# Attention of layer 1: row sums turned and divided out after the values product, bias and maximum in one VectorE operation, turned probabilities copied by two engines

## The diff under test

The bias operation and the maximum become one operation (`tensor_tensor_reduce`) that writes the negated score and its row minimum; the scale of the queries takes the sign and the slope in, and the exponential runs with scale -1. The probabilities stay undivided. POOL spreads the row sums of a step over a 128x128 tile, PE transposes that tile, DVE inverts the block's 512 columns from PSUM, and DVE multiplies the values product by them. The turned probabilities of head 0 are still copied by ACT, those of head 1 now by DVE. The low part of the split moves from DVE to POOL. Three wide normalising operations over 2048 columns become twelve over 512.

```diff
...
...
@@ -947,25 +957,34 @@
             def turned(n):
                 i, rows, wdt = rows_of(n)
                 for p in range(2):
-                    pe.wait_ge(at_n, 2 * n + p + 1)
+                    pe.wait_ge(at_p, 2 * n + p + 1)
                     if n >= 1:
-                        pe.wait_ge(at_pt, 2 * (n - 1) + p + 1)
+                        pe.wait_ge(at_pt[p], n)
                     for s in range(i + 1):
                         mm = pe.transpose(bank[4 + p][:, s * P:(s + 1) * P],
                                           ZB[n % NZ][:, p, s * P:(s + 1) * P], IDENT)
                     mm.then_inc(at_t, 1)
 
             def values(b):
-                pe.wait_ge(at_pt, 2 * TT * (b + 1))
-                if b >= 2:
-                    pe.wait_ge(mix_lo, KT + b - 1)
+                if b >= 1:
+                    pe.wait_ge(at_pv, b)
+                for p in range(2):
+                    pe.wait_ge(at_pt[p], TT * (b + 1))
                 for s in range(TT):
                     for p in range(2):
-                        mm = pe.matmul(bank[6 + b % 2][p * HD:(p + 1) * HD, s * P:W],
+                        mm = pe.matmul(bank[VALUES][p * HD:(p + 1) * HD, s * P:W],
                                        VALL[:, s, b * P + p * HD:b * P + (p + 1) * HD],
                                        PT[b % 2][p][:, s, s * P:W], start=(s == 0), stop=(s == TT - 1),
                                        skip_group_check=True)
                 mm.then_inc(at_o, 1)
+
+            def row_sums(n):
+                i, rows, _ = rows_of(n)
+                pe.wait_ge(at_rw, n + 1)
+                if i == 0 and n >= TT:
+                    pe.wait_ge(at_rb, n // TT)
+                mm = pe.transpose(bank[SUMS][:, rows], RSW[n % 3], IDENT)
+                mm.then_inc(at_rs, 1)
 
             scores(0)
             scores(1)
@@ -974,10 +993,13 @@
                     scores(n + 2)
                 if n >= LAG:
                     turned(n - LAG)
+                    if n > LAG:
+                        row_sums(n - LAG - 1)
                     if n - LAG >= TT and (n - LAG) % TT == 0:
                         values((n - LAG) // TT - 1)
+            row_sums(STEPS - 1)
             values(2 * PAIRS - 1)
-            pe.wait_ge(mix_lo, KT + 2 * PAIRS - 1)
+            pe.wait_ge(at_rb, 2 * PAIRS)
 
             projected(1, HH, HL, (lambda k: pe.wait_ge(mix_hi, KT + k + 1),
                                   lambda k: pe.wait_ge(mix_lo, KT + k + 1)))
@@ -1370,34 +1392,35 @@
 
             def probs(n):
                 i, rows, wdt = rows_of(n)
+                if n >= 8:
+                    act.wait_ge(at_rw, n - 7)
                 for p in range(2):
                     col = n % 8 * 2 + p
-                    act.wait_ge(at_mx, 2 * n + p + 1)
+                    act.wait_ge(at_z, 2 * n + p + 1)
                     z = ZB[n % NZ][:, p, 0:wdt]
-                    act.activation(z, z, ACT.Exp, bias=NMX[:, col:col + 1],
+                    act.activation(z, z, ACT.Exp, bias=NMX[:, col:col + 1], scale=-1.0,
                                    accum_out=RSUM[:, col:col + 1]).then_inc(at_p, 1)
 
             def out_turned(n):
                 i, rows, wdt = rows_of(n)
                 b = n // TT
-                for p in range(2):
-                    act.wait_ge(at_t, 2 * n + p + 1)
-                    if i == 0 and b >= 2:
-                        act.wait_ge(at_o, b - 1)
-                    act.activation(PT[b % 2][p][:, 0:i + 1, rows],
-                                   bank[4 + p][:, 0:wdt].rearrange("p (s t) -> p s t", t=P),
-                                   ACT.Copy).then_inc(at_pt, 1)
+                act.wait_ge(at_t, 2 * n + 1)
+                if i == 0 and b >= 2:
+                    act.wait_ge(at_o, b - 1)
+                act.activation(PT[b % 2][0][:, 0:i + 1, rows],
+                               bank[4][:, 0:wdt].rearrange("p (s t) -> p s t", t=P),
+                               ACT.Copy).then_inc(at_pt[0], 1)
 
             def mixed(b):
-                act.wait_ge(at_o, b + 1)
-                act.activation(HH[:, b, :], bank[6 + b % 2][:, :], ACT.Copy).then_inc(mix_hi, 1)
+                act.wait_ge(at_pv, b + 1)
+                act.activation(HH[:, b, :], PV[b % 2], ACT.Copy).then_inc(mix_hi, 1)
 
             for n in range(STEPS + LAG):
                 if n < STEPS:
                     probs(n)
                 m = n - LAG
                 if m >= 0:
-                    if m >= TT + 1 and m % TT == 1:
+                    if m >= TT + 2 and m % TT == 2:
                         mixed(m // TT - 1)
                     out_turned(m)
             mixed(2 * PAIRS - 1)
...
@@ -1902,55 +1926,62 @@
             for g in range(2):
                 ins = dve.tensor_copy(L1[:, 8 + 2 * g, :], L1[:, 9 + 2 * g, :])
             ins.then_inc(n_used, 1)
-            for n, (lo, wgt, rs) in enumerate(((0, QW[:, 0:1], SQ1[0]), (4, QW[:, 1:2], SQ1[1]),
-                                               (12, pc2(MKN), SQ1[0]))):
+            for n, (lo, rs) in enumerate(((0, SQ1[0]), (4, SQ1[1]), (12, SQ1[0]))):
                 dve.wait_ge(n_rs, n + 3)
-                dve.scalar_tensor_tensor(out=wide(L1[:, lo:lo + 4, :]), in0=wide(L1[:, lo:lo + 4, :]),
-                                         scalar=wgt, in1=wide(rs), op0=mul, op1=mul).then_inc(n_used, 1)
+                for c in range(4):
+                    x = L1[:, lo + c, :]
+                    ins = dve.scalar_tensor_tensor(out=x, in0=x, scalar=QW[:, lo + c:lo + c + 1] if lo < 8 else pc2(MKN),
+                                                   in1=rs[:, c, :], op0=mul, op1=mul)
+                ins.then_inc(n_used, 1)
 
 
             def score(n, p):
+
+
                 i, rows, wdt = rows_of(n)
-                b = n // TT
-                ty, head = b // PAIRS, b % PAIRS * 2 + p
+                b, col = n // TT, n % 8 * 2 + p
                 dve.wait_ge(at_qk, 2 * n + p + 1)
                 if n >= NZ:
                     dve.wait_ge(at_t, 2 * (n - NZ) + p + 1)
-                dve.scalar_tensor_tensor(out=ZB[n % NZ][:, p, 0:wdt],
-                                         in0=BIAS[:, ty, bias_off(i):bias_off(i) + wdt],
-                                         scalar=SLOPE[:, ty * NH + head:ty * NH + head + 1],
-                                         in1=bank[n % 2 * 2 + p][:, 0:wdt], op0=mul, op1=add)\
-                   .then_inc(at_z, 1)
-
-            def top(n, p):
+                if n >= 8:
+                    dve.wait_ge(at_p, 2 * (n - 8) + p + 1)
+                dve.tensor_tensor_reduce(out=ZB[n % NZ][:, p, 0:wdt],
+                                         in0=BIAS[:, b // PAIRS, bias_off(i):bias_off(i) + wdt],
+                                         in1=bank[n % 2 * 2 + p][:, 0:wdt], scale=slope(b, p), scalar=3.0e38,
+                                         op0=add, op1=ALU.min, accum_out=NMX[:, col:col + 1]).then_inc(at_z, 1)
+
+            def out_turned(n):
                 i, rows, wdt = rows_of(n)
-                col = n % 8 * 2 + p
-                dve.wait_ge(at_z, 2 * n + p + 1)
-                dve.tensor_reduce(NMX[:, col:col + 1], ZB[n % NZ][:, p, 0:wdt], AX.X, ALU.max, negate=True)\
-                   .then_inc(at_mx, 1)
-
-            def inverse(n):
-                cols = slice(n % 8 * 2, n % 8 * 2 + 2)
-                dve.wait_ge(at_p, 2 * n + 2)
-                dve.reciprocal(RINV[:, cols], RSUM[:, cols]).then_inc(at_ri, 1)
-
-            def mixed_lo(b):
-                dve.wait_ge(mix_hi, KT + b + 1)
-                dve.tensor_tensor(HL[:, b, :], bank[6 + b % 2][:, :], as_f32(HH[:, b, :]), sub)\
-                   .then_inc(mix_lo, 1)
-
-            for n in range(STEPS):
-                score(n, 0)
-                score(n, 1)
-                top(n, 0)
-                if n >= 1:
-                    inverse(n - 1)
-                top(n, 1)
+                b = n // TT
+                dve.wait_ge(at_t, 2 * n + 2)
+                if i == 0 and b >= 2:
+                    dve.wait_ge(at_o, b - 1)
+                dve.tensor_copy(PT[b % 2][1][:, 0:i + 1, rows],
+                                bank[5][:, 0:wdt].rearrange("p (s t) -> p s t", t=P)).then_inc(at_pt[1], 1)
+
+            def inverse_sums(b):
+                dve.wait_ge(at_rs, TT * (b + 1))
+                dve.reciprocal(RB, bank[SUMS][:, :]).then_inc(at_rb, 1)
+
+            def scaled_values(b):
+                dve.wait_ge(at_rb, b + 1)
+                dve.wait_ge(at_o, b + 1)
+                if b >= 2:
+                    dve.wait_ge(mix_lo, KT + b - 1)
+                dve.tensor_tensor(PV[b % 2], bank[VALUES][:, :], RB, mul).then_inc(at_pv, 1)
+
+            for n in range(STEPS + LAG):
+                if n < STEPS:
+                    score(n, 0)
+                    score(n, 1)
                 m = n - LAG
-                if m >= TT + 1 and m % TT == 1:
-                    mixed_lo(m // TT - 1)
```

(62 more changed lines are left out.)

## The computation

```python
q, k = rms_norm(q, q_norm), rms_norm(k, k_norm)          # per head, N = 64
sc = einsum('bqhn,bshn->bqhs', q, k) * N ** -0.5         # scores
sc = sc - m * dist[:, :, None, None, :]                  # m = ALiBi slope of the head
sc = where(allowed, sc, -inf)                            # causal, and the chosen keys
pr = softmax(sc, axis=-1)
o = einsum('bqhs,bshn->bqhn', pr, v)
out = concatenate([o_c, o_d], axis=-1) @ w_out
```

## Where the time went without the edit

| | before |
|---|---|
| median of 3 runs | 1541.04 us (1536.08 to 1543.99) |
| the profiled execution's own time | 1540.86 us |
| its span | 1539.0 us |
| PE busy over the span | 1437.9 us (93%) |
| DVE, ACT, POOL busy over the span | 675.8, 605.3, 568.0 us |
| attention stage, first scores to first matmul of the projection | 1042.2 to 1127.0 us |
| mean granted PE clock, as a share of full speed | 0.973 |

### One profiled run, no edit

The page is one execution under the profiler, slowest core; times in us unless marked ns, Lnnn a source line. Parts: engine busy times, 40 slices in busy tenths (PEclk is TensorE's granted clock), DMA queues, the critical chain, the costliest instruction groups (busy, mean ns, idle before and its releaser), DMA issues.

```text
span 1539.0 us, 24474 instructions
## 1 busy us (share of the span) xinstructions
PE 1437.9 (93%) x10273; PEld 1152.2 (75%) x10273; DVE 675.8 (44%) x1059; ACT 605.3 (39%) x872; POOL 568.0 (37%) x265
## 2 busy tenths in 40 slices
PE   7999989888769999999999899978999999999998
PEld 5787668888757888888887687744468888888886
DVE  4666657767553413223143206868823314122231
ACT  5425553433344413232232435467834313232231
POOL 3543331001033343434344232417934343434341
PEclk9999999999779999999999899999999999999999
DMA  4332300000113232232323221210012323232231
GB/s 140 96 96 69 82 1 3 3 3 3 57 55 100 92 100 92 91 101 84 107 82 90 75 82 56 82 55 1 1 55 83 109 82 107 85 95 96 85 105 55
DMA packets 128391, 109.99 MB, mean 71 GB/s; under 512 B 10678, under 2 KB 126512, under 8 KB 128304
## 3 DMA queue, kind: packets, MB, share of 16 engines
q1 hardware_dynamic: 127712, 107.64, 22.8%
q10 hardware_dynamic: 592, 1.07, 0.2%
HBM read 106.60 MB, written 2.10 MB: 71 GB/s over the span
## 4 chain that ended last, share of the span: by engine, by line
PE 79%; DVE 11%; ACT 5%; issue 2%; POOL 2%; DMA 0%; DVEq 0%; ACTq 0%; SPq 0%; POOLq 0%
PE ps L508 22%; PE ps L503 22%; PE ps L504 22%; PE ps L640 5%; POOL lower L2092 2%; DVE lower L1879 2%; DVE lower L1875 1%; PE ps L655 1%; ACT lower L1377 1%; PE ps L648 1%; PE ps L540 1%; DVE lower L1864 1%; PE ps L744 1%; PE ps L617 1%; DVE lower L1658 1%
## 5 line engine op out<-in xcount | busy, mean ns | idle before, releaser
L2060 POOL TENSOR_TENSOR w_lo<-lower,w_hi 128x2048 fp32r<-128x2048 f32 x84 | 387.5, 4613 | 637.6 <-ACT w_hi L1033 637.6
L503 PE MATMUL ps<-h_hi,w_hi 128*128 128x512 f32 x792 | 314.9, 398 | 8.0 <-ACT h_hi L1038 5.0
L504 PE MATMUL ps<-h_hi,w_lo 128*128 128x512 f32 x792 | 313.5, 396 | 0.0
L1033 ACT ACTIVATE w_hi<-lower 128x2048 fp32r<-128x2048 f32 x84 | 160.2, 1907 | 242.8 <-PE ps L508 242.8
L508 PE MATMUL ps<-h_lo,w_hi 128*128 128x512 f32 x792 | 202.0, 396 | 0.5
L503 PE MATMUL ps<-a_hi,w_hi 128*128 128x512 f32 x480 | 189.1, 394 | 0.0
L504 PE MATMUL ps<-a_hi,w_lo 128*128 128x512 f32 x480 | 189.1, 394 | 0.0
L503 PEld LDWEIGHTS ps<-h_hi,w_hi 128*128 128x128 f32 x792 | 149.7, 189 | 46.2 <-issue 11.4
L508 PEld LDWEIGHTS ps<-h_lo,w_hi 128*128 128x128 f32 x792 | 148.7, 188 | 38.0 <-DVE h_lo L1581 2.5
L504 PEld LDWEIGHTS ps<-h_hi,w_lo 128*128 128x128 f32 x792 | 149.7, 189 | 35.8 <-issue 0.5
L1824 DVE TENSOR_TENSOR lower<-lower,ps 128x512 f32<-128x512 f32 x64 | 44.0, 687 | 268.7 <-PE ps L508 268.7
(11 more groups left out here) (356 smaller groups left out, 1972.7 us busy)
## 6 DMA issues: line engine op xcount, KB each, us to landing
lower<-in_mlp_w_dram SPq DMA_DIRECT2D x64, 1024.0 KB, 5.3
lower<-in_ev_w_in_dram SPq DMA_DIRECT2D x30, 512.0 KB, 3.8
lower<-in_od_w_in_dram SPq DMA_DIRECT2D x10, 1024.0 KB, 5.1
lower<-in_ev_w_out_dram SPq DMA_DIRECT2D x4, 1024.0 KB, 5.1
lower<-in_od_w_out_dram SPq DMA_DIRECT2D x4, 1024.0 KB, 4.9
out_dram<-lower SPq DMA_DIRECT2D x4, 512.0 KB, 3.2
lower<-in_od_w_in_dram SPq DMA_DIRECT2D x6, 256.0 KB, 3.8
upper<-in_x_dram SPq DMA_DIRECT2D x1, 1024.0 KB, 7.3
```

The source lines that it names most:

```text
L503: pe.matmul(o, wh, xh, start=(i_ == 0), stop=False)
L504: pe.matmul(o, wl, xh, start=False, stop=False)
L1033: act.activation(WH[:, u % 2, :, 0:w], RAW[:, u % 2, :, 0:w], ACT.Copy).then_inc(hi_ready, 1)
L2060: pool.tensor_tensor(WL[:, u % 2, :, 0:w], RAW[:, u % 2, :, 0:w], as_f32(WH[:, u % 2, :, 0:w]), ALU.subtract)\
```

## A guess before measuring

A closed ring of waits between DVE and PE was to bound the attention stage: thirty steps of 3.1 us, values product, fill and drain made 106 us, 21 more. 1541 + 21.5 + 11 (reciprocal, clock) gave about 1573 us, range 1555 to 1602.

## Timing with the edit

New time over old: 1.0256, so slower.

| | before | after |
|---|---|---|
| median (runs) | 1541.23 us (4) | 1578.72 us (4) |
| ratio of after to before | | 1.0256, 95% interval 1.0236 to 1.0277 |
| span of the profiled execution | 1539.0 us | 1574.0 us |
| attention stage | 1042.24 to 1127.04: 84.8 us | 1040.38 to 1162.04: 121.7 us |
| granted PE clock over the stage | 0.94 | 0.80 |

What follows compares the result with a forecast made beforehand.

Steps and rivals of the forecast that it cites:

- The loop: Attention stage, between DVE and PE: bias operation, scores, transposes and copy wait in a ring, 3.1 us a step.
- scores: PE's score products in each step of the attention stage, forecast at about 0.75 us a step.
- The size of the loop: Attention stage: 3.1 us a step, plus 0.8 in each of 7 blocks and fill and drain; 106 us, 21 more.
- bias pair: DVE's two bias operations of a step: 1.39 us at 512 columns, about 1.0 at the mean of 320.
- Reciprocal and clock: DVE's 512-column reciprocal, up to 2 us a block, and PE's lower clock, 0 to 12 us; 11 us for both.
- the loop's term: Growth of the attention stage from the ring of waits, 21 us, with 0.5 for the split normalisation: 21.5 us.
- The other side: Attention stage: transposes come in time, PE sets a step of about 2.2 us, kernel 1533 us; faster had 7%.
- The normalisation in twelve pieces: Attention stage: splitting the wide normalising operations was to add 0.5 us.

## Review

### Why the prediction was right

The main cause of the 37.5 us is a loop of waits that VectorE's share of the copies closed; put alone into the kernel before, that copy made it 37.8 us slower (1577.71 against 1539.88 us), and with it back on ScalarE the changed kernel took 1537.28 instead of 1578.72 us. The prediction had this loop and its direction; it mis-sized two of its terms, and these errors partly cancelled.

- **The loop: right.** The prediction said that the copy of step n-2 waits for transposes that stand on PE behind the scores of step n+2, which wait for VectorE's operation of step n, and that the next bias operation stands behind the copy, so that a step takes the sum of these pieces and not the time of the longest. The profile after has this chain, with 47.1 us of VectorE waiting for transposes. Putting the copy one iteration later, with no work changed, brought 32.6 us back (1546.10 us): nearly all of the cost is the order, not the load.
- **The size of the loop: over-sized.** The sum was 3.1 us a step (bias pair 1.0, scores 0.75, transposes 0.9, copy 0.45) and 0.8 for the values product, so 13.2 us a block; with the reciprocal replaced by a plain copy, and at the full clock, a block took 12.33. The pair was over-sized, since the scores of the first head wait only for the first of its two operations. In the chain of waits of that block (start, length, what) the pair of 256 columns has 0.43 us:

```profile
1097.08 0.43 DVE lower L1948 x2
1097.51 0.04 issue
1097.56 1.46 PE ps L954 x4
```

Two other pairs of the block have 0.56 and 0.28 us, and that of 512 columns runs beside the values product: 1.3 us in three steps where 3.0 had been put. The scores went the other way, with 1.12, 1.46, 0.96 and 0.63 us, 4.2 in four steps where 3.0 had been put. Also, the copy and the next bias pair overlap: in the changed kernel a copy of 0.56 us started at 1098.29 and the pair behind it at 1098.76, 0.47 us later. The six inner blocks at 12.33 us make 74.0 us, and the first and last parts of that run 24.6, so 98.6 against 84.8 before: 14 us where 21 had been forecast.
- **Reciprocal and clock: under-sized.** Together they had been given 11 us. The bounds for the reciprocal, 0.7 to some 3 us from the time of two columns, for which the prediction shows no working, ended a little low: it took 3.35 us. Its cost on the path (over a copy of the same size) was 1.8 us a block, as against "up to 2"; another 3.4 us went into the stage's first and last parts, which took 28.0 us with it and 24.6 without, so about 14 us in all. Two of the six inner blocks ran near half the clock at 18.4 us instead of 14.1, and one at 14.5, which makes 9.0 us; the range given for it was 0 to 12. So 23 us where 11 had been taken. How the 23 us fall on the two depends on the order of counting: replacing the reciprocal by the copy took only 10.2 us off the stage (121.66 to 111.44), as five of the six inner blocks then ran below the full clock and lost 12.8 us by it in place of 9.0.
- **The sum.** 13.8 + 14 + 9 make 36.8, the stage's 36.9 us; the forecast was 32.5, since the loop's term (with half a microsecond for the normalisation) was 8 us too large and the other 12 too small. The time, 1578.72 us, lies 6 us above the likeliest value; that it is so near is in part luck. Nor do the three add up as independent costs: opening the loop by order alone gave back 32.6 us, more than its own 14; with it the clock rose from 0.80 to 0.93, and the reciprocal no longer stood in a closed loop. With the copies on ScalarE the reciprocal cost 7.2 us (1537.28 against 1530.10).
- **The clock was a follower.** In the changed kernel PE was busy for 9.89 us of a block of 14.10 at a clock of 0.99, and in the block behind it the clock was 0.55. With ScalarE copying for both heads it was busy for 9.14 of 9.74 us, and the clock stood at 1.00 in that block and the one behind it. The Trainium skill, "TensorE: Matmul & The Clock Gate", Part 1, says that "the default state is throttled, and activity releases the throttle". By that rule, a kernel that makes PE wait pays twice; the trace agrees in direction, with 0.80 over the stage when PE waited on the loop and 0.97 with the copies on ScalarE.
- **The other side** was that the loop does not bind, for 1533 us. With the copies back on ScalarE and the reciprocal kept the kernel took 1537.28 us, and 1530.10 with the reciprocal replaced by a plain copy besides: so the work taken off GpSimd and the fused operation are worth some 10.5 us (against 1540.58 for the kernel before), measured without the division, but the loop and the reciprocal cost more.
- **The normalisation in twelve pieces** was put at 0.5 us: the last four take 2.75 us in the trace of the changed kernel with ScalarE's copies, the wide one took 2.36 before, so 0.4 us for the last group, the one that the stage waits for.

### What to carry to other kernels

Before work is moved to an engine that has room, write down in which order that engine and its partner issue, and follow the waits once around: if engine A's next operation stands behind one that waits for B, and B's stands behind one that waits for A's operation just before, the steps add up, whatever the busy shares say. Issuing the consumer one iteration later can open such a loop without touching the work; here that was worth 32.6 us of 37.5. Such waits can cost more than the steps themselves: here the clock over the stage was 0.80 with the loop closed and 0.97 with the copies back on ScalarE. And an instruction that was cheap at 2 columns has to be priced anew at 512.

### What the runs showed of the hardware

- VectorE's reciprocal from PSUM took 3352 ns for 128x512 float32, and a copy of the same shape 692 ns. With 157 ns for two columns in SBUF, that is (3352 - 157) / 510, or 6.3 ns a column. The Trainium skill, "VectorE: DVE Perf Modes", "First, the fixed hardware budget", says that the reciprocal is an iterative divide in the engine's pipeline, with a repeat count of 8. The trace agrees that a reciprocal takes longer than a copy of its size; the ratio of the whole instructions is 4.8 here.
- The fused bias operation with a running minimum took 680 ns at 512 columns with an accumulator read of 83 ns behind it, which overlaps the next operation, where the two operations before took 739 and 672 ns:

```profile
L1948 DVE CUSTOM_DVE_ANT_0 lower<-upper,ps 128x512 f32<-128x512 f32 x14 | 9.0, 680 | 0.0
...
L1948 DVE DVE_READ_ACCUMULATOR2_ANT lower<- 128x1 f32 x64 | 5.3, 83 | 0.0
```

- In the changed kernel a block of four steps grew from 14.1 to 18.4 us where the clock was near its lower level (0.55), while a block at a clock of 0.88 took 14.10 us, as did the one at 0.99: in the one at 0.88 the values product took 4.07 us, from 1075.77 to 1079.84, and the reciprocal beside it ended only at 1080.54. With the reciprocal replaced by a copy, a dip to 0.88 did show, 14.03 against 12.33 us.
